# Order of the SBUF tensors in a two-layer encoder with experts: large operands first, all behind the high parts at odd multiples of 64 bytes

### What does this kernel compute?

```python
def hybrid_mixer(h, w_in, vg, vb, ws, bs, cw, w_out):
    p = h @ w_in
    a = real part of the 2-D Fourier transform of p[..., :W_A]
    u, v = gelu(p[..., OFF_B:OFF_C]) in two halves
    g = u * (spatial matmul of layernorm(v) + bs)
    y = b_gate * depthwise_conv_centred(c_gate * xc, cw)
    return jnp.concatenate([a, g, y], axis=-1) @ w_out

def swiglu(h, wg, wu, wd):
    return (jax.nn.silu(h @ wg) * (h @ wu)) @ wd

def reference(...):
    h = x
    for i in range(DEPTH):
        h = h + hybrid_mixer(rmsnorm(h, norm_mix_g[i]), ...)
        hn = rmsnorm(h, norm_ffn_g[i])
        if i % 2 == 0:
            h = h + swiglu(hn, dense_w_gate[j], dense_w_up[j], dense_w_down[j])
        else:
            h = h + moe_swiglu(hn, router_w[j], moe_w_gate[j], moe_w_up[j], moe_w_down[j])
    return rmsnorm(h, norm_final_g)
```

### Which lines change?

The small tensors, `one_row` among them, move behind the large ones. An unused tensor `shift_w` of 64 bytes stands between `w_hi` and `w_lo`. So `w_lo`, h, hn, xT, late, sg, ident, iota, gain0, hmul, hT, pick, pickT, mixT and late_mix begin at odd multiples of 64 bytes; raw and `w_hi` stay at multiples of 128. No instruction is added or removed.

```diff
         raw = sb("raw", [P, RAW, SLOT])
         w_hi = sb("w_hi", [P, SPLIT, SLOT], F32R)
+        sb("shift_w", [P, 16])
         w_lo = sb("w_lo", [P, SPLIT, SLOT], F32R)
...
         iota = sb("iota", [P, P])
-        one_row = sb("one_row", [P, E])
         gain0 = sb("gain0", [P, D])
...
-        tab = sb("tab", [P, ITEMS + 2, TAB])
-        cur = sb("cur", [P, 2, TAB])
-        stat = sb("stat", [P, 4, 2 * (DEPTH * 2 + 1)])
...
-        eps_c = sb("eps_c", [P, 1])
-        topi = sb("topi", [P, NT, E], U32)
...
-        steer = sb("steer", [1, OVER + 2], I32)
...
         late_mix = sb("late_mix", [P, 2, SLOT])
+        tab = sb("tab", [P, ITEMS + 2, TAB])
+        cur = sb("cur", [P, 2, TAB])
+        stat = sb("stat", [P, 4, 2 * (DEPTH * 2 + 1)])
+        topi = sb("topi", [P, NT, E], U32)
+        one_row = sb("one_row", [P, E])
+        eps_c = sb("eps_c", [P, 1])
+        steer = sb("steer", [1, OVER + 2], I32)
```

### Where does the old version spend its time?

How to read it: one execution, slowest core, us unless ns; L and a number is a source line. 1 busy time by engine, 2 the same in 40 slices (tenths; PEclk the granted TensorE clock), 3 DMA queues, 4 the chain that set the end, 5 groups by cost and what they waited for, 6 DMA issues and landing times.

```text
span 1394.7 us, 18962 instructions
## 1 busy us (share of the span) xinstructions
PE 1375.9 (99%) x7056; PEld 1162.4 (83%) x7056; DVE 1094.3 (78%) x813; ACT 899.9 (65%) x685; POOL 10.4 (1%) x27
## 2 busy tenths in 40 slices
PE   8999999999999999999999999999999999999996
PEld 7989999979888888888888888888888888888885
DVE  5584444455788888888888888888898888888886
ACT  5354443353567777777777777777777777776774
POOL 1000000000000000000000000000000000000000
PEclk9999999999999999999999999999999999999999
DMA  9846555543989989998999999899989989998940
GB/s 335 273 140 209 184 187 191 185 125 121 363 323 360 374 330 351 370 370 323 367 369 336 345 373 373 312 371 370 358 321 369 373 307 365 374 370 313 373 180 32
DMA packets 195703, 420.68 MB, mean 302 GB/s; under 512 B 6849, under 2 KB 41921, under 8 KB 195665
## 3 DMA queue, kind: packets, MB, share of 16 engines
q1 hardware_dynamic: 194800, 418.01, 83.2%
q0 software_dynamic: 864, 2.15, 0.5%
HBM read 419.09 MB, written 1.05 MB: 301 GB/s over the span
## 4 chain that ended last, share of the span: by engine, by line
PE 97%; DVE 1%; DMA 1%; issue 0%; ACT 0%; DVEq 0%; SPq 0%
PE pU L979 9%; PE pU L977 9%; PE pU L978 9%; PE pG L977 9%; PE pG L979 9%; PE pG L978 9%; PE pY L977 8%; PE pY L979 8%; PE pY L978 8%; PE pS L977 3%; PE pS L979 3%; PE pS L978 3%; PE pS L1231 2%; PE pS L1185 1%; PE pU L1185 1%; DMA raw<-in_w_in_dram 1%
## 5 line engine op out<-in xcount | busy, mean ns | idle before, releaser
L638 DVE TENSOR_TENSOR w_lo<-raw,w_hi 128x2048 fp32r<-128x2048 f32 x201 | 458.1, 2290 | 153.6 <-ACT w_hi L430 153.6
L430 ACT ACTIVATE w_hi<-raw 128x2048 fp32r<-128x2048 f32 x201 | 384.6, 1914 | 150.5 <-PE pY L979 58.5
L638 DVE TENSOR_TENSOR w_lo<-late,w_hi 128x2048 fp32r<-128x2048 f32 x144 | 328.2, 2287 | 38.2 <-ACT w_hi L430 38.2
L430 ACT ACTIVATE w_hi<-late 128x2048 fp32r<-128x2048 f32 x144 | 275.9, 1916 | 76.4 <-PE pY L979 44.6
L977 PE MATMUL pY<-w_hi,hT_hi 128*128 128x512 f32 x448 | 177.8, 397 | 1.5 <-issue 1.5
L977 PE MATMUL pG<-w_hi,xT_hi 128*128 128x512 f32 x448 | 179.0, 400 | 0.0
L979 PE MATMUL pY<-w_hi,hT_lo 128*128 128x512 f32 x448 | 177.2, 396 | 0.0
L978 PE MATMUL pY<-w_lo,hT_hi 128*128 128x512 f32 x448 | 177.0, 395 | 0.0
L979 PE MATMUL pG<-w_hi,xT_lo 128*128 128x512 f32 x448 | 175.0, 391 | 0.0
L979 PE MATMUL pU<-w_hi,xT_lo 128*128 128x512 f32 x448 | 174.7, 390 | 0.0
L978 PE MATMUL pG<-w_lo,xT_hi 128*128 128x512 f32 x448 | 174.5, 389 | 0.0
(11 more groups left out here) (238 smaller groups left out, 1913.2 us busy)
## 6 DMA issues: line engine op xcount, KB each, us to landing
late<-in_moe_w_gate_dram SPq DMA_DIRECT2D x56, 1024.0 KB, 6.1
raw<-in_moe_w_up_dram SPq DMA_DIRECT2D x56, 1024.0 KB, 6.4
raw<-in_moe_w_gate_dram SPq DMA_DIRECT2D x48, 1024.0 KB, 6.2
late<-in_moe_w_down_dram SPq DMA_DIRECT2D x48, 1024.0 KB, 5.4
late<-in_moe_w_up_dram SPq DMA_DIRECT2D x40, 1024.0 KB, 7.3
raw<-in_moe_w_down_dram SPq DMA_DIRECT2D x40, 1024.0 KB, 6.7
late_mix<-in_moe_w_down_dram SPq DMA_DIRECT2D x24, 1024.0 KB, 6.1
raw<-in_w_in_dram SPq DMA_DIRECT2D x16, 1024.0 KB, 6.9
```

The source lines that it names most:

```text
L430: act.activation(slot_hi(n), slot_raw(n), ACT.Copy).then_inc(hi_ready, 1)
L638: dve.tensor_tensor(slot_lo(n), slot_raw(n), slot_hi(n).bitcast(F32), ALU.subtract).then_inc(lo_ready, 1)
```

### What were the times without the change?

| | |
|---|---|
| median of 3 executions | 1397.69 us (1396.76 to 1398.62) |
| the profiled execution: own time, span | 1396.5 us, 1394.7 us |
| granted TensorE clock, mean | 0.998 of full |
| TensorE matmul busy | 1375.9 us (99%) |
| VectorE busy | 1094.3 us (78%) |
| ScalarE busy | 899.9 us (65%) |
| DMA, mean over the span | 302 GB/s |

### What happened to the run time?

New time over old: 1.0133, so slower.

The changed kernel took 1416.63 us (1415.76 to 1417.21), beside 1398.15 us before (the median of four executions; that of three was 1397.69): ratio 1.0133, 95% interval 1.0115 to 1.015. It is slower by 18.5 us. 1385.5 us had been forecast.

A forecast was written before the change was run, and what follows sets the result against it. The prediction took TensorE's matmul-to-matmul step as the bound, with slack on VectorE, ScalarE and the DMA queues. 1397.7 - 12.4 = 1385.3 us; it forecast 1385.5 us, range 1383 to 1399.

The forecast's parts named there:

- the time is set by TensorE's pace: Whole kernel: TensorE carries 97% of the chain of waits, so the step from one matmul to the next counts.
- 12.4 us could be won back: Matmuls holding hT (1608), mixT (192) and pickT (about 64): together 1864 x 6.7 ns = 12.4 us, all on the path.
- the nine steps read: Timeline before, 512 columns: nine matmuls take 2.04 us with xT held (226.7 ns each), 2.10 us with hT (233.3 ns).
- these 6.7 ns: Longer step with hT held, read as the price of one more 64-byte piece of a 512-byte stationary row.
- The check by size: 6.7 ns is 16 columns at 2.4 per ns, 16 float32 are 64 bytes; a 128-byte piece would be 13 ns.
- The way to slower that was named: Stationary rows need 128-byte starts: 2868 xT and 480 w_lo matmuls take 6.7 ns more, +22 us, 1420 us; slower chance 0.16.

### Why was the prediction wrong?

The main cause, outright: the mean pace of TensorE depends on how the SBUF tensors that it reads in turn are placed against each other, and not on where each of them starts. What counts is the distance between the starts of the stationary tensor and of the streamed tensors, with whole multiples of 256 bytes left out (256 and 512 bytes were tried and acted as zero). The streamed tensors are w_hi and w_lo, the high and low parts of the weights. Where the stationary tensor had distance zero to both, a 512-column matmul stepped in 227 ns, in every layout and for xT and hT alike. The 64-byte tensor was put between w_hi and w_lo, so that w_lo and all activations moved away from w_hi together; the mean step became 234.4 ns with xT and 234.6 ns with hT. With the 64-byte tensor taken out the kernel took 1386.5 us. With it taken out and every large tensor, raw and w_hi too, moved by the same 64 bytes it took 1386.0 us.

The plainest single case is a kernel in which w_hi and w_lo stayed in place, xT was moved on by 64 bytes and hT by 512: it stepped in 233.3 ns with xT and 227.4 ns with hT. Its steps with xT were as long while ScalarE (233.0 ns) or VectorE (233.1 ns) ran nothing. Before the change hT's few steps with both idle took 233.5 ns (6 steps), and with every large tensor at a multiple of 128 bytes 227.2 ns (10 steps); and where the DMA engines moved 125 to 209 GB/s, between 100 and 300 us, the step with hT was 233.0 ns, as against 233.1 ns between 420 and 1380 us, where they moved 307 to 374 for all but the end. So the work of the other engines is not what makes the long step. TensorE's loads of stationary operands and its matmuls do overlap: in the changed kernel they are busy for 1160.7 and 1396.4 us of a span of 1415.5 us. That the loads and the streams get in each other's way in SBUF is the likely reason, but it is argued and not shown.

The balance: about 2868 matmuls hold xT, whose step went from 227.2 to 234.4 ns, +20.6 us. 1800 hold hT or mixT, 233.1 to 234.6 ns, +2.7 us. 1440 matmuls with 256 columns went from 119.9 to 117.8 ns, -3.0 us. Together +20.3 us. The two profiled executions, from which these steps are, differ by 20.7 us and the medians by 18.5 us. The 64 matmuls that hold pickT stream parts of xT and not weights, contrary to what the description of the kernel before says; their distance went from 32 to 0 bytes and their step from 233.3 to 231.6 ns, 0.1 us in all.

Point by point:

- The prediction said that the time is set by TensorE's pace, and neither by waits nor by the loads. That was right. TensorE keeps 97% of the chain, the loads into late land in 6.0 us (6.1 before), and its busy time grew by 20.5 us of the 20.8 us by which the profiled span grew.
- It said that matmuls that hold hT stepped 6.7 ns longer than those that hold xT before the change, and that 12.4 us could be won back. The long step was real, though smaller over 420 to 1380 us (233.1 against 227.2 ns, 5.9 ns) than over the nine steps read. The gain was there to be had, but this change doesn't reach it: it came with all large tensors at multiples of 128 bytes, 10.5 us of the forecast 12.4 us. Here the step with hT went from 233.1 to 234.6 ns.
- The step that failed is the reading of these 6.7 ns as a matter of hT's own start, one more 64-byte piece to be read of the 512 bytes that a stationary operand has in each partition, cured by a start at any multiple of 64. So the forecast put the price of moving xT at nothing; it was 20.6 us. Before the change hT was 32 bytes out of place against the weights and xT was not. From those two cases "badly aligned" and "at a distance from the other operand" can't be told apart, and the prediction took the first and never named the second. Yet the change keeps the start of w_hi and moves the start of everything that is multiplied with it.
- The check by size (6.7 ns are 16 columns, 16 float32 are 64 bytes) doesn't hold. A distance of 32 bytes costs 5.9 to 6.2 ns in the mean, one of 64 bytes 5.9 ns, one of 128 bytes 5.4 ns: the price hardly changes with the distance, so that its nearness to 16 columns says nothing of 64 bytes.
- The way to slower that was named, a stationary row that has to begin at a multiple of 128 bytes, gave 1420 us and is close to the measured 1416.6 us for the wrong reason. With every large tensor at an odd multiple of 64 bytes the kernel took 1386.0 us, which that rule would have put near 1417 us. It also wanted 480 matmuls with w_lo held to become slower, and they became faster. Had only the number been compared, this rule would have been taken for shown.

What stays in the way of a full account: the prices of the streams don't add up. In each product two matmuls stream w_hi and one streams w_lo. With distance 64 to both the mean step is 233.3 ns. With 64 to w_hi and zero to w_lo it is 234.4 to 234.6 ns, longer still. With zero to w_hi and only w_lo displaced it is 232.0 ns, 4.8 ns over the best for one stream in three.

Nor does a matmul's own distance say how long its own step is. In the changed kernel, with xT held, the step that begins with the matmul at distance zero, the one that streams w_lo, is the longest (237.3 ns in the mean). After the first matmul that streams w_hi it is 235.4 ns, and after the second 230.0 ns, where nearly every step is either 225 to 226 or 234 to 235 ns. With only w_lo displaced, even the step between two matmuls that stream w_hi, both at distance zero, is 232.2 ns. So the neighbours count too. In all layouts with such mixed distances w_lo is also displaced against w_hi, and no run separates this distance, between the two tensors that stream in turn, from that of the stationary tensor to each. For the changed kernel it is therefore shown that the tensors' places against each other cost the time, but not which pair costs how much. Nor do the runs show what in the memory or the engine has the period of 256 bytes.

The Trainium skill, page "TensorE: Matmul & The Clock Gate", section "Step-by-step: what each phase is for", says that TensorE has two independent read ports into SBUF, one for the streamed operand and one for the stationary one, and that loading the next weights takes no read bandwidth from the running matmul. The traces agree that the two overlap (the loads' 188 ns vanish behind the steps), but not that they are without effect on each other: the same two operands, moved against one another by 64 bytes, cost 5.9 ns per matmul. The measurement decides on the pace; no run shows whether read bandwidth is what is lost.

### What carries over to other kernels?

When matmuls follow one another without a gap and one group of them steps a few per cent longer than another of the same shape, compare the starts of both their operands in SBUF and not each start by itself. Small tensors allocated among the large ones set these distances unseen. Putting the large ones first, so that all pairs differ by a multiple of 256 bytes, was worth 10.5 us of 1397 here, and a stray 64 bytes between the high and the low parts cost 30.2 us. A size that fits a mechanism is not evidence for it: before trusting one, look for a second reading of the same contrast and ask what it makes of the change.

### What did the runs show of the hardware?

- 512 columns at a mean granted clock of 0.995 to 0.998 of full, stationary and streamed tensors in phase (their starts a multiple of 256 bytes apart): 227 ns per matmul, with all tensors at multiples of 128 bytes as with all 64 bytes past them. Out of phase by 32, 64 or 128 bytes: 232.3 to 233.3 ns. With the distance differing between the high and the low parts: 231.1 to 234.6 ns in the mean.
- A distance of 256 bytes or 512 bytes behaves as zero: 226.8 and 227.4 ns with hT held.
- With 256 columns the sign turns. Weights held and xT streamed stepped in 119.9 ns in phase, and in 117.8 ns with xT 64 bytes further than w_hi and w_lo, and also with only w_lo displaced by 64 bytes and xT 512 bytes on. With w_lo displaced by 64 bytes and xT 128 bytes on it was 119.9 ns between 130 and 284 us. No run explains it. On 1440 matmuls it is 3.0 us, and it is needed for the sums: for xT alone displaced, 2868 x 5.9 ns - 3.0 us = 13.9 us (measured 14.6 us), and for w_lo alone displaced, 4732 x 4.8 ns - 3.0 us = 19.7 us (measured 19.7 us), both against 1386.45 us.
- VectorE and ScalarE hardly changed: VectorE's subtraction of a 2048-element slot took 2290 ns before and 2292 ns after for raw, with its output moved by 64 bytes, and ScalarE's copy 1914 and 1913 ns.
